# A hybrid attention, recurrence and linear-attention layer on eight cores: heads' outputs in two PSUM banks, cache loads moved, and nine weight splits from GpSimd to VectorE

## The chip, the cores and the metric

The kernel runs on all 8 cores of one Trainium2 chip, as one launch; every core executes the same program on its own rows. The metric is the device time in microseconds of the slowest core. The engines of a core are TensorE (PE in the profile, its weight loads PEld), VectorE (DVE), ScalarE (ACT), GpSimd (POOL) and SyncE (SP, which issues most DMAs here).

## The reference

One layer of a streaming encoder for two groups of requests, one prompt of 512 rows and 8 samples of 16 new rows each with 256 cached ones, all with 1024 columns in f32. Sandwich RMSNorms stand around a mixer with three branches and around a feed-forward part:

```python
xn = rms_norm(x, g); z = xn @ w_in          # split into the inputs of the branches
# A: forgetting attention, 8 heads x 128; logit += c_t - c_s, c = cumsum(log f)
s = q @ k.T * 128 ** -0.5 + cq[..., :, None] - ck[..., None, :]
o = softmax(where(mask, s, -inf)) @ v       # samples: over cached keys and values too
# B: causal conv of width 4, RG-LRU in 8 diagonal blocks, times a gelu gate
# C: gated linear attention, 4 heads, d_k 128, d_v 256
mix = sum_b(sigmoid(gate_b(xn)) * (y_b @ w_branch[b])) @ w_out
x = x + rms_norm(mix)
x = x + rms_norm(relu(rms_norm(x) @ w_up) ** 2 @ w_down)
```

New keys, values, log forget values and the recurrent states are outputs too.

## The kernel before, in words

**Rows and columns.** Each core computes 80 rows of its own (OWN): cores 0 to 3 have 48 prompt rows and two samples of 16, cores 4 to 7 have 80 prompt rows. What a row needs of the rows before it (keys, values, recurrences) a core computes anew over a window of T = 512 columns, of which the last 80 are its own.

**Weights in two parts.** All large products are taken in f32 precision by splitting both sides into a high part that TensorE takes in its fast f32 form and a low part, the rest. The weights are cut into units of 128 x 1024 f32 (512 KB), 184 in all (NU), in the order of the list UNITS, which is written out by hand and is the same for all engines. A unit u goes through four steps: SyncE loads it into a slot of w_raw (9 slots; 8 more, called w_raw_tail, once the last GLA values are computed, when the space of the normed input is free); ScalarE casts it to its high part, w_hi (L858, 5 slots); VectorE subtracts to get the low part, w_lo (L1204, into the raw slot); TensorE takes x_hi * w_hi, x_lo * w_hi and x_hi * w_lo. The semaphores w_hi and w_lo count the units, and SP loads a slot again when TensorE has finished the unit in it. ScalarE and VectorE split up to five units ahead of TensorE: calls of hi_after(unit) and lo_after(unit), strewn through their programs, say how far they go at that point. For 9 units, the list POOL_LO, GpSimd subtracts in place of VectorE (low_part, L444, semaphore pool_lo), so that TensorE looks at two counts: LO_COUNT[u] for VectorE's, and the place in POOL_LO for GpSimd's.

**Three forms of product.** own (L525) applies a unit to the core's 80 rows: 6 matmuls of 512 columns. wide (L537) makes a transposed 128 x 512 block over the whole window: 24 matmuls. values (L547) makes rows of values for the whole window.

**Order of the stages.** First the norm of the window's rows; the forget gates; the first merge gates and queries. Then attention in 4 pairs of heads. In a pair p TensorE does: keys of two heads (wide), values of both, four own units ("fills", columns of the merge gates) among which it turns the probabilities of head h (turn_probs) and multiplies them with the values (times_v, L616 and L618), the same for head h + 1, and then the inputs of two LRU blocks (wide "lx"), an own unit of the LRU gate ("lg") after each, and the small gate matmuls of the block (lru_gates, L646). Four GLA heads follow, filled with the branch projections of A and B ("br"), then the projection of the last branch (BR2), the out projection (OUT), the residual and second norm (x2, L1607 to L1614), the feed-forward part ("up", "dn"), and the last norm.

**What is around the heads' outputs.** times_v(h) sums in PSUM, in OFOX, columns 768 to 847 of the banks A56 (KEYS = 768), whose columns 0 to 767 hold the scores. ScalarE first copies the turned probabilities from PSUM to SBUF (L935), which releases times_v; when its matmuls are done (o_pe) ScalarE copies the high part of the output (fox_out, L939), and VectorE the low part (fox_low, L1308, semaphore yf), which reads OFOX as well. times_v(h) waits for yf >= h, since it writes the same region.

**VectorE's order** is a hand-written list of calls. Among them, in the attention stage, fox_low(h), and then the LRU block: lru_conv (L1383 to L1392) over 512 columns and the scan (L1329, L1330). In the GLA heads L1486 and L1487 write the branch's high and low parts; after each branch product L1363 and L1367 merge it into the sum.

**GpSimd's order** (L436 to L474) is one loop over the pairs: it stores new keys and adds the cached ones (cached_keys), loads the LRU gates' weights (load_gates), loads cached keys and values of a pair (load_cache: CK and VP have two halves, p % 2, and for p >= 2 the load waits for o_pe, until TensorE is done with the pair before the last), stores new values (L464), copies the conv's last columns (conv_tails, L449), and splits one unit in each of pairs 1 to 3. The other six units of POOL_LO it splits after the GLA states are stored.

## Time and profile before

| What | us |
|---|---|
| Three timed runs | 601.77, 601.39, 552.58 |
| Their median | 601.39 |
| The profiled execution's own time | 551.88 |
| Its span, on core 6, the slowest | 550.0 |
| Spans of the eight cores | 546.4 to 550.0 |
| TensorE busy on core 6 | 510.4 (93%) |
| VectorE busy | 404.2 (73%) |
| ScalarE busy | 342.2 (62%) |
| GpSimd busy | 86.6 (16%) |

HBM read is 107.35 MB per core, 200 GB/s in the mean over the span. The profile is of one execution and shows the slowest core; the trace has all eight. A span goes from a core's first instruction to its last, so the execution's own time is a little longer. Busy shares are means over stages with different limits. Numbers such as L1204 are lines of the kernel before; lines are gone in the kernel after, up to 16 of them, so L1204 is L1188 there, L616 is L601 and L1614 is L1598.

### The profile page before, as it was taken

What the parts mean: (1) busy time and instruction counts of PE and PEld (TensorE: products, weight loads), DVE (VectorE), ACT (ScalarE), POOL (GpSimd) and SP (SyncE); (2) the same over time, 40 slices, a digit from 0 to 9 for tenths busy, and PEclk for the clock granted to TensorE, in tenths of its full rate; (3) what the DMA queues carried; (4) which work ended last, traced back from release to release, by engine and by line L of the source; (5) the groups of instructions that cost most, each with busy time, mean ns of one, the idle gap of its engine ahead of it and who ended that gap; (6) DMA issues with size and microseconds to landing.
All of it is one profiled execution on the core that took longest, in us unless ns stands there. A gap on an engine that the chain in (4) does not pass through costs nothing.

```text
span 550.0 us, 7108 instructions; the slowest of 8 cores (546.4 to 550.0 us)
## 1 busy us (share of the span) xinstructions
PE 510.4 (93%) x2658; PEld 384.5 (70%) x2658; DVE 404.2 (73%) x561; ACT 342.2 (62%) x478; POOL 86.6 (16%) x95
## 2 busy tenths in 40 slices
PE   4896996999999989999989999999999969999995
PEld 3573785878777867787757879789796536666663
DVE  3759826596769675967687885774548999999894
ACT  4886623275628471756289774683745649888772
POOL 1532000111032101210210011000003741222000
PEclk9898897999999998999999999999999999999998
DMA  8999843541653172317464386643319999999990
GB/s 232 335 306 256 268 135 111 197 128 51 214 189 114 52 236 76 127 52 226 180 213 141 124 223 171 229 156 114 114 44 324 306 338 349 319 332 342 326 339 26
DMA packets 31030, 110.21 MB, mean 200 GB/s; under 512 B 3872, under 2 KB 4224, under 8 KB 30740
## 3 DMA queue, kind: packets, MB, share of 16 engines
q1 hardware_dynamic: 27972, 99.65, 56.2%
q0 software_dynamic: 3024, 10.10, 6.2%
q8 instruction: 21, 0.34, 0.3%
q14 instruction: 13, 0.11, 0.1%
HBM read 107.35 MB, written 2.39 MB: 200 GB/s over the span
## 4 chain that ended last, share of the span: by engine, by line
PE 57%; DVE 21%; ACT 9%; issue 5%; DVEq 0%; ACTq 0%
PE psum L525 26%; PE psum L537 14%; PE psum L547 9%; DVE w_lo L1204 7%; ACT w_hi L858 3%; DVE small L1297 1%; DVE arena_a L1294 1%; DVE arena_b L1329 1%; PE psum L616 1%; PE psum L646 1%; PE psum L783 1%; DVE arena_b L1324 1%; ACT arena_a L930 1%; ACT L930 1%; ACT arena_b L964 1%
## 5 line engine op out<-in xcount | busy, mean ns | idle before, releaser
L1204 DVE TENSOR_TENSOR w_lo<-w_raw,w_hi 128x1024 fp32r<-128x1024 f32 x139 | 174.5, 1286 | 33.1 <-ACT w_hi L858 28.0
L858 ACT CAST w_hi<-w_raw 128x1024 fp32r<-128x1024 f32 x140 | 143.5, 1049 | 82.9 <-PE psum L537 45.0
L537 PE MATMUL psum<-xn_hi_lo,w_hi 128*128 128x512 f32 x320 | 102.3, 401 | 0.0
L547 PE MATMUL psum<-w_hi,xn_hi_lo 128*128 128x256 f32 x512 | 94.3, 286 | 0.5 <-DVE arena_a L1213 0.4
L547 PEld LDWEIGHTS psum<-w_hi,xn_hi_lo 128*128 128x128 f32 x512 | 80.2, 191 | 2.4 <-DVE arena_a L1213 1.6
L525 PE MATMUL psum<-w_hi,xn_hi_lo 128*80 128x512 f32 x208 | 71.8, 428 | 7.3 <-DVE w_lo L1204 7.2
L547 PE MATMUL psum<-w_lo,xn_hi_lo 128*128 128x256 f32 x256 | 72.4, 283 | 0.0
L537 PEld LDWEIGHTS psum<-xn_hi_lo,w_hi 128*128 128x128 f32 x320 | 60.3, 190 | 16.7 <-issue 4.1
L537 PE MATMUL psum<-xn_hi_lo,w_lo 128*128 128x512 f32 x160 | 63.1, 394 | 0.0
L525 PE MATMUL psum<-w_hi,mix_x_hi_lo 128*80 128x512 f32 x160 | 51.7, 405 | 2.4 <-DVE w_lo L1204 1.3
L525 PEld LDWEIGHTS psum<-w_hi,xn_hi_lo 128*80 128x80 f32 x208 | 31.3, 158 | 26.1 <-issue 8.0
L547 PEld LDWEIGHTS psum<-w_lo,xn_hi_lo 128*128 128x128 f32 x256 | 49.0, 191 | 0.0
L1204 DVE TENSOR_TENSOR w_lo_tail<-w_raw_tail,w_hi 128x1024 fp32r<-128x1024 f32 x36 | 45.7, 1299 | 2.4 <-ACT w_hi L858 1.7
L858 ACT CAST w_hi<-w_raw_tail 128x1024 fp32r<-128x1024 f32 x39 | 40.7, 1052 | 10.2 <-PE psum L525 9.4
L525 PE MATMUL psum<-w_lo,xn_hi_lo 128*80 128x512 f32 x104 | 42.7, 411 | 0.0
L525 PE MATMUL psum<-w_hi,arena_a_r 128*80 128x512 f32 x128 | 39.8, 391 | 0.0
L537 PEld LDWEIGHTS psum<-xn_hi_lo,w_lo 128*128 128x128 f32 x160 | 30.3, 190 | 6.5
L525 PEld LDWEIGHTS psum<-w_hi,mix_x_hi_lo 128*80 128x80 f32 x160 | 23.0, 150 | 15.4 <-DVE w_lo L1204 1.8
L525 PE MATMUL psum<-w_hi,branch_hi_lo 128*80 128x512 f32 x96 | 31.2, 406 | 1.3 <-DVE branch_hi_lo L1487 1.3
L525 PEld LDWEIGHTS psum<-w_hi,arena_a_r 128*80 128x80 f32 x128 | 18.8, 148 | 10.4
L525 PEld LDWEIGHTS psum<-w_lo,xn_hi_lo 128*80 128x80 f32 x104 | 16.3, 157 | 9.4 <-issue 1.6
L930 ACT ACTIVATE arena_a<-arena_a,small 80x768 f32<-80x768 f32 x8 | 7.5, 938 | 23.8 <-DVE small L1298 23.8
(275 smaller groups left out, 761.0 us busy)
## 6 DMA issues: line engine op xcount, KB each, us to landing
w_raw<-in_wu SPq DMA_DIRECT2D x145, 512.0 KB, 5.7
w_raw_tail<-in_wu SPq DMA_DIRECT2D x39, 512.0 KB, 14.1
arena_a<-in_ck POOLq DMA_DIRECT2D x4, 512.0 KB, 7.6
arena_a<-in_vp POOLq DMA_DIRECT2D x4, 512.0 KB, 10.7
arena_b<-in_xt SPq DMA_DIRECT2D x4, 432.0 KB, 10.0
lru_w<-in_wax POOLq DMA_DIRECT2D x8, 128.0 KB, 2.8
arena_a<-in_s POOLq DMA_DIRECT2D x1, 1024.0 KB, 8.1
out_gs_new<-arena_a POOLq DMA_DIRECT2D x1, 1024.0 KB, 10.7
```

The source lines that it names most:

```text
L525: mm = pe.matmul(out, src(2 * i + kk, x), w[:, kk * HALF:(kk + 1) * HALF], start=(i == 0 and kk == 0 and j == 0), stop=(i == parts - 1 and ...
L537: mm = pe.matmul(bank, w_[w][:, k, :], XHL[:, k, x, :], start=(i == 0), stop=(i == len(passes) - 1))
L547: mm = pe.matmul(H2[:, t * 2 * P:(t + 1) * 2 * P], XHL[:, k, x, t * P:(t + 1) * P], w(u + k // 4)[:, (k % 4) * 256:(k % 4 + 1) * 256], sta ...
L616: pe.matmul(OFOX, VN[:, t, cols], PT[:, t * OWN:(t + 1) * OWN], start=(t == 0), stop=False)
L646: mm = pe.matmul(A56[:, i * T:(i + 1) * T], WAX[:, n % 2, i, :], XC[:, n % 2, :], start=True, stop=True)
L783: mm = pe.matmul(out[:, lo_:hi_], SST[:, i, half], GQ[:, lo_:hi_], start=False, stop=(i == NSEG - 1))
L858: act.copy(high(u), raw_of(u)).then_inc(w_hi, 1)
L930: act.activation(S[:, h % 2, :], S[:, h % 2, :], ACT.Exp, bias=so[:, at:at + 1], accum_out=so[:, at + 1:at + 2]).then_inc(p_exp, 1)
L964: act.activation(MM, MM, ACT.Sqrt).then_inc(root_done, 1)
L1204: dve.tensor_tensor(low(u), raw_of(u), high(u).bitcast(F32), ALU.subtract).then_inc(w_lo, 1)
L1294: dve.scalar_tensor_tensor(out=s, in0=A56[0:OWN, 0:KEYS], scalar=DH_SCALE, in1=MASK, op0=ALU.mult, op1=ALU.add).then_inc(s_sb, 1)
L1297: st(dve.tensor_reduce(so[:, at + 2:at + 3], s, AX.X, ALU.max))
```

## The change

It has three parts.

1. OFOX becomes two regions. Even heads keep columns 768 to 847 of A56; odd heads take columns 0 to 79, where scores stood, in the other bank. times_v(h) waits for yf >= h - 1 (from h = 2), so for the head before the last.
2. The cached keys and values of pair 1 are loaded after pair 0's values are stored, and not at the start with those of pair 0. The loads of pairs 2 and 3 move from pairs 0 and 1 to pairs 1 and 2, behind cached_keys.
3. POOL_LO is gone: VectorE splits all units. The 9 units are three of the LRU gate in pairs 1 to 3 (the second lg unit of each pair), two of BR2, three of OUT, and the third of "up" 0. LO_COUNT[u] becomes u + 1, and the semaphore pool_lo goes.

```diff
-POOL_LO = [AT_UNIT[u] for u in (LG_FILL[3], LG_FILL[5], LG_FILL[7])]
-NLO = len(POOL_LO)
-POOL_LO += [AT_UNIT[u] for u in (BR2[3], BR2[6], OUT[1], OUT[4], OUT[7], ("up", 0, 2))]
-LO_COUNT = [sum(v not in POOL_LO for v in range(u + 1)) for u in range(NU)]
...
-        OFOX = A56[:, KEYS:KEYS + OWN]
+        OFOX = [A56[:, KEYS:KEYS + OWN], A56[:, 0:OWN]]
...
             load_cache(0)
-            load_cache(1)
...
-                if p < 2:
-                    load_cache(p + 2)
+                if p in (1, 2):
+                    load_cache(p + 1)
                 pool.wait_ge(vo_sb, p + 1)
                 pool.dma_start(v_d[:, h:h + 2, :], VN[P - OWN:P, NT - 1, :].rearrange("p (h d) -> p h d", d=P)).then_inc(v_stored, 16)
+                if p == 0:
+                    load_cache(1)
...
-                if p > 0:
-                    low_part(POOL_LO[p - 1])
...
-            for u in POOL_LO[NLO:]:
-                low_part(u)
...
-                if u in POOL_LO:
-                    pe.wait_ge(pool_lo, POOL_LO.index(u) + 1)
-                else:
-                    pe.wait_ge(w_lo, LO_COUNT[u])
+                pe.wait_ge(w_lo, u + 1)
...
-                if h > 0:
-                    pe.wait_ge(yf, h)
+                if h > 1:
+                    pe.wait_ge(yf, h - 1)
...
             def lo_first(n):
                 for u in range(split[0], n):
-                    if u not in POOL_LO:
-                        dve.wait_ge(w_hi, u + 1)
-                        dve.tensor_tensor(low(u), raw_of(u), high(u).bitcast(F32), ALU.subtract).then_inc(w_lo, 1)
+                    dve.wait_ge(w_hi, u + 1)
+                    dve.tensor_tensor(low(u), raw_of(u), high(u).bitcast(F32), ALU.subtract).then_inc(w_lo, 1)
                     split[0] = u + 1
```

VectorE's order in pair 1 of attention, from the probabilities of head 3 to the conv of LRU block 2; before:

```order
L1304 TENSOR_SCALAR arena_a<-arena_a,small 80x768 [waits dve_step]
L1204 TENSOR_TENSOR w_lo<-w_raw,w_hi 128x1024 [waits w_hi] x4
L1308 TENSOR_TENSOR branch_hi_lo<-psum,branch_hi_lo 128x80 [waits yf_hi]
L1204 TENSOR_TENSOR w_lo<-w_raw,w_hi 128x1024 [waits w_hi]
L1308 TENSOR_TENSOR branch_hi_lo<-psum,branch_hi_lo 128x80 [waits yf_hi]
L1213 TENSOR_TENSOR arena_b<-psum,rnorm 128x512 [waits xc_done,lc_sb,pe_unit]
L1383 SCALAR_TENSOR_TENSOR conv_fix<-arena_b,cols 128x6 [waits xp_sb]
L1385 TENSOR_SCALAR arena_b<-arena_b,cols 128x512
```

And the same place after the change:

```order
L1288 TENSOR_SCALAR arena_a<-arena_a,small 80x768 [waits dve_step]
L1188 TENSOR_TENSOR w_lo<-w_raw,w_hi 128x1024 [waits w_hi] x5
L1292 TENSOR_TENSOR branch_hi_lo<-psum,branch_hi_lo 128x80 [waits yf_hi]
L1188 TENSOR_TENSOR w_lo<-w_raw,w_hi 128x1024 [waits w_hi]
L1292 TENSOR_TENSOR branch_hi_lo<-psum,branch_hi_lo 128x80 [waits yf_hi]
L1197 TENSOR_TENSOR arena_b<-psum,rnorm 128x512 [waits xc_done,lc_sb,pe_unit]
L1367 SCALAR_TENSOR_TENSOR conv_fix<-arena_b,cols 128x6 [waits xp_sb]
L1369 TENSOR_SCALAR arena_b<-arena_b,cols 128x512
```

One split more stands in front of the first fox_low, behind the other four (the unit that GpSimd split); the rest is as before.

VectorE's order between the merge of branch 1's second half and the first half of x2 (L1574 writes the low part of the mix, L1581 begins the norm's factor); before:

```order
L1363 SCALAR_TENSOR_TENSOR gates<-gates,psum 80x512 [waits pe_unit]
L1367 TENSOR_TENSOR gates<-gates 80x512 [waits br_done]
L1204 TENSOR_TENSOR w_lo_tail<-w_raw_tail,w_hi 128x1024 [waits w_hi] x2
L1574 SCALAR_TENSOR_TENSOR mix_x_hi_lo<-psum,mix_x_hi_lo 128x4x80 [waits mixh_sb]
L1363 SCALAR_TENSOR_TENSOR gates<-gates,psum 80x512 [waits pe_unit]
L1367 TENSOR_TENSOR gates<-gates 80x512 [waits br_done]
L1204 TENSOR_TENSOR w_lo_tail<-w_raw_tail,w_hi 128x1024 [waits w_hi] x2
L1574 SCALAR_TENSOR_TENSOR mix_x_hi_lo<-psum,mix_x_hi_lo 128x4x80 [waits mixh_sb]
L1204 TENSOR_TENSOR w_lo<-w_raw,w_hi 128x1024 [waits w_hi] x3
L1581 TENSOR_SCALAR small<-small 80x1 [waits mo_sq,res_in]
L1605 TENSOR_TENSOR gates<-psum,arena_b 80x512
L1607 TENSOR_TENSOR gates<-gates,arena_b 80x512 [waits mo_done]
```

And after it:

```order
L1347 SCALAR_TENSOR_TENSOR gates<-gates,psum 80x512 [waits pe_unit]
L1351 TENSOR_TENSOR gates<-gates 80x512 [waits br_done]
L1188 TENSOR_TENSOR w_lo_tail<-w_raw_tail,w_hi 128x1024 [waits w_hi] x2
L1558 SCALAR_TENSOR_TENSOR mix_x_hi_lo<-psum,mix_x_hi_lo 128x4x80 [waits mixh_sb]
L1188 TENSOR_TENSOR w_lo_tail<-w_raw_tail,w_hi 128x1024 [waits w_hi]
L1347 SCALAR_TENSOR_TENSOR gates<-gates,psum 80x512 [waits pe_unit]
L1351 TENSOR_TENSOR gates<-gates 80x512 [waits br_done]
L1188 TENSOR_TENSOR w_lo_tail<-w_raw_tail,w_hi 128x1024 [waits w_hi] x2
L1558 SCALAR_TENSOR_TENSOR mix_x_hi_lo<-psum,mix_x_hi_lo 128x4x80 [waits mixh_sb]
L1188 TENSOR_TENSOR w_lo_tail<-w_raw_tail,w_hi 128x1024 [waits w_hi]
L1188 TENSOR_TENSOR w_lo<-w_raw,w_hi 128x1024 [waits w_hi] x4
L1565 TENSOR_SCALAR small<-small 80x1 [waits mo_sq,res_in]
```

Two splits more, then, one behind each write of the mix's low part, and one more before the norm's factor. Ahead of these rows there is one before branch 1's merge and one more behind the last GLA head's output; the sixth stands behind x2.

GpSimd's order from the start of pair 0 (out_k_new, the first row, and out_v_new are the stores of keys and values; lf the log forget values) to the keys of pair 1; before:

```order
L438 TENSOR_TENSOR arena_a<-arena_a 128x256 [waits ck_in0]
L431 DMA lru_w<-in_wax 128x256
L460 DMA out_lf_new<-logf_own 8x80 [waits negc_done]
L402 DMA arena_a<-in_ck 128x1024 [waits o_pe]
L403 DMA arena_a<-in_vp 128x4x256
L464 DMA out_v_new<-arena_a 80x256 [waits vo_sb]
L449 COPY conv_last<-arena_b 128x6 [waits xp_sb] x2
L436 DMA out_k_new<-arena_a 128x80 [waits kh_sb]
L438 TENSOR_TENSOR arena_a<-arena_a 128x256 [waits ck_in1]
```

And after:

```order
L433 TENSOR_TENSOR arena_a<-arena_a 128x256 [waits ck_in0]
L426 DMA lru_w<-in_wax 128x256
L450 DMA out_lf_new<-logf_own 8x80 [waits negc_done]
L454 DMA out_v_new<-arena_a 80x256 [waits vo_sb]
L398 DMA arena_a<-in_ck 128x1024
L399 DMA arena_a<-in_vp 128x4x256
L439 COPY conv_last<-arena_b 128x6 [waits xp_sb] x2
L431 DMA out_k_new<-arena_a 128x80 [waits kh_sb]
L433 TENSOR_TENSOR arena_a<-arena_a 128x256 [waits ck_in1]
```

The two loads that stand here before are pair 2's, with a wait for o_pe; those after are pair 1's, without one. Pair 2's come one pair later, behind its two cached_keys.

## Rows read from the trace of the kernel before

**Rows 1.** Spans and mean granted TensorE clock of each core.

```profile
core 3: 549.1 us, clock 0.975
```

**Rows 2.** TensorE's waits by line and releaser, core 6: sum, count, longest (us).

```profile
PE psum L616 <- DVE branch_hi_lo L1308: 3.8, 3, 1.9
...
PE psum L817 <- DVE arena_b L1614: 2.9, 1, 2.9
PE psum L646 <- DVE arena_b L1392: 1.8, 2, 1.6
...
PE psum L525 <- DVE branch_hi_lo L1487: 1.3, 1, 1.3
```

**Rows 3.** Windows: stretch, length; PE, PEld, DVE, ACT, POOL; PEclk, DMA share, GB/s.

```profile
419.00:455.00 36.00, 29.39 (x129) 18.03 (x127) 32.79 (x39) 22.80 (x32) 20.24 (x6) 0.95 1.00 328
536.00:538.00 2.00, 2.00 (x11) 1.26 (x10) 1.91 (x2) 1.63 (x3) 0.00 (x0) 1.00 0.09 37
```

**Rows 4.** The page's 40 slices: DMA share in tenths, 13.75 us each.

```profile
DMA  8999843541653172317464386643319999999990
```

**Rows 5.** Timeline of TensorE and ScalarE at two odd heads: start, us, instruction, [wait].

```profile
148.15 0.57 ACT L935 COPY arena_a<-psum 128x480 f32<-128x480 f32 x1
...
149.31 1.09 PE L616 MATMUL psum<-arena_a 128*128 128x80 f32 x8 [0.89 <-DVE branch_hi_lo L1308]
...
201.77 0.57 ACT L935 COPY arena_a<-psum 128x480 f32<-128x480 f32 x1
...
203.87 1.09 PE L616 MATMUL psum<-arena_a 128*128 128x80 f32 x8 [1.91 <-DVE branch_hi_lo L1308]
```

**Rows 6.** Chain of waits in order of time: one lx product in two pairs.

```profile
150.85 5.50 PE psum L537 x24
...
205.40 7.12 PE psum L537 x24
```

**Rows 7.** Timeline of GpSimd and VectorE, the convs of three LRU blocks.

```profile
157.30 2.39 POOL L444 TENSOR_TENSOR w_lo<-w_raw,w_hi 128x1024 fp32r<-128x1024 f32 x1
...
157.27 2.71 DVE L1385 TENSOR_SCALAR arena_b<-arena_b,cols 128x512 f32<-128x512 f32 x1
...
167.17 0.54 DVE L1385 TENSOR_SCALAR arena_b<-arena_b,cols 128x512 f32<-128x512 f32 x1
...
267.29 4.66 DVE L1387 SCALAR_TENSOR_TENSOR arena_b<-arena_b,cols 128x512 f32<-128x512 f32 x3
```

**Rows 8.** Timeline of ScalarE, the gates of the last LRU block.

```profile
287.68 0.82 ACT L958 ACTIVATE arena_b<-arena_b,lru_c 128x512 f32<-128x512 f32 x1 [1.07 <-DVE arena_b L1330]
```

**Rows 9.** Timeline of GpSimd and VectorE, 424 to 448.

```profile
429.83 9.83 POOL L444 TENSOR_TENSOR w_lo_tail<-w_raw_tail,w_hi 128x1024 fp32r<-128x1024 f32 x2 [3.35 <-ACT w_hi L858]
...
424.14 2.43 DVE L1486 CAST branch_hi_lo<-arena_a 128x160 fp32r<-128x160 f32 x1
...
437.72 7.49 DVE L1204 TENSOR_TENSOR w_lo<-w_raw,w_hi 128x1024 fp32r<-128x1024 f32 x3
...
445.91 2.10 DVE L1607 TENSOR_TENSOR gates<-gates,arena_b 80x512 f32<-80x512 f32 x1
```

**Rows 10.** Instructions of one line, core 6: least, median, most ns; first to last start.

```profile
L1486 DVE CAST branch_hi_lo<-arena_a x4: 243/244/2431, 338.8 to 424.1; 128x160 fp32r<-128x160 f32 x4
...
L1367 DVE TENSOR_TENSOR gates<-gates x4: 686/771/1317, 392.0 to 433.8; 80x512 f32<-80x512 f32 x4
```

**Rows 11.** Timeline, end of the feed-forward part: casts, last splits, last weights' matmuls.

```profile
533.35 1.05 ACT L858 CAST w_hi<-w_raw_tail 128x1024 fp32r<-128x1024 f32 x1 [0.33 <-DMA w_raw_tail<-in_wu]
...
537.49 1.05 ACT L858 CAST w_hi<-w_raw_tail 128x1024 fp32r<-128x1024 f32 x1 [0.32 <-PE psum L525]
...
536.10 3.70 DVE L1204 TENSOR_TENSOR w_lo_tail<-w_raw_tail,w_hi 128x1024 fp32r<-128x1024 f32 x3 [0.44 <-ACT w_hi L858]
...
542.75 0.62 PE L525 MATMUL psum<-w_hi,arena_a_r 128*80 128x512 f32 x2
```

**Rows 12.** The page's DMA issues: KB each, median us from issue to landing.

```profile
arena_a<-in_vp POOLq DMA_DIRECT2D x4, 512.0 KB, 10.7
```

More of the change, by code:

```diff
@@ L284, in build @@
         dve_step, act_step, consts = sems("dve_step act_step consts")
[L285 to L286 removed]
+        score_consts, y_stored, sq_sum, rown_done, ffo_done, sqo, sso_pe, xon_done, xoh_done, xo_done, sq_ready, ss_pe, rstd_done, xh_done, xl_done = sems(
+            "score_consts y_stored sq_sum rown_done ffo_done sqo sso_pe xon_done xoh_done xo_done sq_ready ss_pe rstd_done xh_done xl_done")
         wsh_done, wsl_done, ffg_pe, ff_act, negc_done, c4_ln, c4_done = sems(
@@ L439, in cached_keys @@
                                    ALU.add).then_inc(kc_sb, 1)
-            def low_part(u):
-                pool.wait_ge(w_hi, u + 1)
-                pool.tensor_tensor(low(u), raw_of(u), high(u).bitcast(F32), ALU.subtract).then_inc(pool_lo, 1)
             def conv_tails(n):
@@ L533, in wide @@
                 w_ = [w.rearrange("p (k n) -> p k n", n=P) for w in (high(u), low(u))]
-                pe.wait_ge(w_lo, LO_COUNT[u])
+                pe.wait_ge(w_lo, u + 1)
                 passes = [(k, x, w) for k in range(KT) for x, w in ((0, 0), (1, 0), (0, 1))]
@@ L542, in values @@
                 u = AT_UNIT[(name, i, 0)]
-                pe.wait_ge(w_lo, LO_COUNT[u + 1])
+                pe.wait_ge(w_lo, u + 2)
                 passes = [(k, x, w) for k in range(KT) for x, w in ((0, high), (1, high), (0, low))]
@@ L611, in times_v @@
                     pe.wait_ge(s_sb, h + 2)
-                if h > 0:
-                    pe.wait_ge(yf, h)
+                if h > 1:
+                    pe.wait_ge(yf, h - 1)
                 cols = slice((h % 2) * P, (h % 2 + 1) * P)
                 for t in range(NT):
-                    pe.matmul(OFOX, VN[:, t, cols], PT[:, t * OWN:(t + 1) * OWN], start=(t == 0), stop=False)
+                    pe.matmul(OFOX[h % 2], VN[:, t, cols], PT[:, t * OWN:(t + 1) * OWN], start=(t == 0), stop=False)
                 for e in range(2):
-                    mm = pe.matmul(OFOX, VP[:, h // 2 % 2, e, cols], PT[:, (NT + e) * OWN:(NT + e + 1) * OWN], start=False,
-                                   stop=(e == 1))
+                    mm = pe.matmul(OFOX[h % 2], VP[:, h // 2 % 2, e, cols], PT[:, (NT + e) * OWN:(NT + e + 1) * OWN],
+                                   start=False, stop=(e == 1))
                 mm.then_inc(o_pe, 1)
@@ L938, in fox_out @@
                 act.wait_ge(o_pe, h + 1)
-                act.copy(YHL[:, h, 0, :], OFOX).then_inc(yf_hi, 1)
+                act.copy(YHL[:, h, 0, :], OFOX[h % 2]).then_inc(yf_hi, 1)
             def gates_out(n):
@@ L1307, in fox_low @@
                 dve.wait_ge(yf_hi, h + 1)
-                dve.tensor_tensor(YHL[:, h, 1, :], OFOX, YHL[:, h, 0, :].bitcast(F32), ALU.subtract).then_inc(yf, 1)
+                dve.tensor_tensor(YHL[:, h, 1, :], OFOX[h % 2], YHL[:, h, 0, :].bitcast(F32), ALU.subtract).then_inc(yf, 1)
             def lru_input(n):
```

2 lines of the change are left out of this document (removed).

## The prediction

> **What bounds the kernel now.** I read the spans of the cores first, then busy time by stretch, then the table of waits, then the timelines of the engines around each long wait. Eight cores run the same program and the slowest sets the time. The profiled execution took 551.88 us, with a span of 550.0 on core 6; what lies around the span is 1.9. The median of the three runs shown, 601.39, belongs to executions of another kind than this one and the run of 552.58; my sum and my forecast are for executions of the profiled kind. Core 3 spans 549.1 [rows 1], so what only core 6 loses is worth no more than the 0.9 between them.
>
> TensorE is busy for 93% of the span: a saving counts only where it shortens one of its waits or raises its clock. Two stages matter. In the attention stage TensorE waits three times for VectorE's fox_low, 3.8 us in all [rows 2]. From 419 to 455, where the last branch and the out projection run, TensorE is busy for 29.4 of 36 us and VectorE for 32.8 [rows 3]: VectorE is the bound there. From there almost to the end the DMA engines are full too (share 1.00 and 328 GB/s in that stretch, nine tenths and more in each slice up to the last, 0.09 from 536 to 538) [rows 3, 4]: the weights of the feed-forward part stream in at their own pace. TensorE's early waits, before the second pair, hang on the gate sums and the first softmax on VectorE and ScalarE, which the change leaves alone.
>
> **Two PSUM regions.** An odd head's times_v no longer waits for fox_low of the head before. Late next are its own turned probabilities (ScalarE, L935). In the first case L935 ends at 148.15 + 0.57 = 148.72; with 0.15 for the hand-over TensorE starts at 148.87 and not at 149.31: 0.44 saved. In the second it ends at 202.34, so 202.49 and not 203.87: 1.38 [rows 5]. The third repeats the first, 0.44. Sum 2.26 of the 3.8; the rest becomes waits on L935. Pair 0 has no such wait and gains nothing.
>
> After the second wait the clock fell: the 24 wide matmuls of lx took 7.12 us and not 5.50 as a pair earlier [rows 6]. If that wait shrinks from 1.91 to about 0.5, this 1.6 should go on core 6, since the first wait (0.89) had no such effect. For the slowest core I count 0.9, the distance to core 3, which may not have paid it. Ends: 0 and 1.6.
>
> **Nine splits from GpSimd to VectorE.** One split (L1204) costs VectorE 3.70 / 3 = 1.2 us [rows 11]; GpSimd needs 2.39 where VectorE lets it run, and 4.9 each in the two that take 9.83 together [rows 7, 9]. While GpSimd splits, VectorE is held: L1385 takes 2.71 and not 0.54 exactly beside the split at 157.30 [rows 7]. So a moved split costs 1.2 and gives back what it held.
>
> Three of the nine are in the attention stage. Each stands in front of fox_low(h), for which TensorE waits no longer, and behind the pair's other splits, which TensorE needs first; after fox_low(h + 1) VectorE waits for lx anyway. So they cost nothing; if that cover were gone, 3 x 1.2 = 3.6. What they give back, about 2.2 each in the convolutions, is off TensorE's path in the first two pairs. In the last pair L1387 x3 takes 4.66, twice an undisturbed trio, and TensorE then waits 1.6 for the last convolution [rows 2, 7]. That wait goes, but the end of this stage is set by ScalarE's chain (the gates of the last LRU block, then the queries, which TensorE needs); in it a wait of 1.07 for the scan on VectorE is what can shrink [rows 8]. Ends: 0 and 1.6; I take 0.8, nearest to that row.
>
> Six are between 417 and the start of the feed-forward part. VectorE was held four times there: L1486 2.43 and not 0.24 (+2.19), L1367 1.32 and not 0.69 (+0.63), three L1204 7.49 and not 3.70 (+3.79), L1607 2.10 and, being of L1367's size, not 0.69 (+1.41) [rows 9 to 11]. Sum 8.0 given back. Of the six splits one falls into an idle stretch of VectorE before it merges branch 1, four lie on its path before the first half of x2 (L1614), 4 x 1.2 = 4.8, the sixth behind it. So L1614 comes 8.0 - 4.8 = 3.2 earlier, and with two short idle spots of VectorE filled (0.8 together) 4.0. TensorE's side of it: its wait of 1.3 for the last GLA head (L1487) goes, since L1486 now ends before it asks; the wait of 2.9 for L1614 keeps its length and starts 4.0 earlier [rows 2]. The sixth split delays the second norm and with it the first square on GpSimd, about 0.5. That leaves 3.5. Ends: -6.0 (rival B) and 4.0.
>
> Does it last to the end? Only if the weights are there. Near the end one cast already waits for the DMA (533.35), while the last one, at 537.49, waits for TensorE [rows 11]. The stream ends between 536.2 (0.09 of 2 us) and 537, so the last cast can start about 0.6 earlier; the last split then ends at 539.2 and not at 539.8, and TensorE, which takes the last weights at 542.75, can do so 3.0 + 0.6 = 3.6 earlier. What is saved before the stream starts moves the stream too (it starts when the last GLA values free their slots); what is saved behind that is capped at 3.6. With a little friction: 3.4.
>
> The Trainium skill (DMA: Bandwidth & Descriptors, section Where 436 GB/s comes from) puts one core's share of HBM at about 358 GB/s. By that a stream at 328 could still gain a tenth of its time, as an estimate, and the cap would not bind; by the row it does. The sum differs by 0.1.
>
> **The cache loads.** Pair 1's load moves from the start of the kernel to after pair 0's values; those of pairs 2 and 3 follow the keys of the pair before. One load takes 10.7 us to land [rows 12], and a pair lasts about 54 (149.31 to 203.87 [rows 5]); most of one lies between issue and first reader. I cost it at nothing: in the early stretch it relieves the DMA, but TensorE waits there for VectorE's order. Ends: nothing, since no TensorE wait there is on a transfer, and +10.7, if a pair's cache came a whole load late. The store of pair 0's values no longer sits behind the wait on o_pe; nobody waited for it.
>
> **Sum.** 551.9 - 2.26 - 0.9 - 0.8 - 3.4 = 544.5 us, or -1.3%.
>
> **Rivals.**
> A, the forecast: 544.5, own range 541 to 547.
>
> B, VectorE pays and gets nothing back (the slower side). Place: 419 to 455, VectorE at 91%. If the long L1204, L1607 and L1486 are not GpSimd's doing but come with the full DMA engines of that stretch, five splits add 5 x 1.2 = 6.0 to the bound engine: 551.9 - 2.26 - 0.9 + 6.0 = 554.7. It decides once less than 2.8 of the 8.0 comes back. For it: DMA share 1.00 just there. Against: at 157 VectorE is held in the same way, and from the start of GpSimd's split to its end.
>
> C, the weight stream takes all of the later gain: 551.9 - 2.26 - 0.9 - 0.8 = 547.9. For it: a cast is already released by the DMA at 533. Against: the 3.0 us between the last split and its use. The Trainium skill (SBUF — State Buffer, section A bandwidth-pool intuition that's wrong) calls HBM almost always the end-to-end bottleneck; the trace bears it out only for the last few weights.
>
> D, more comes back: the stream ends softer, the wait for the last convolution and a further spell at the lower clock go too: 551.9 - 2.26 - 1.6 - 1.6 - 4.0 - 1.6 = 540.8.
>
> E, the second region does nothing, because times_v waits for ScalarE as long: 551.9 - 0.8 - 3.4 = 547.7. Against: L935 ended before fox_low each time.
>
> **How the numbers follow.** A 0.53, C 0.14, E 0.05, D 0.18, B 0.10. The range goes from 540.5 to 549.5: A, C and E, and most of D; B is left out. Two per cent, about what a measurement of this kernel can tell from no change, is 11 us: faster than 540.9 needs the better half of D and a tail of A, 0.14; slower than 562.9 needs a cache load that comes too late, 0.03; the rest, 0.83, lies within.
>
> **What would show it.** Right: no TensorE wait on fox_low but waits of about 0.5 on L935 at the odd heads; L1385 at 0.54 and L1486 at 0.24 everywhere; the first L1614 about 9 us earlier on core 6 (2.3 + 1.6 + 0.8 + 4.0); more casts released by the DMA in the last 50 us. Wrong: long L1204 without GpSimd beside them (B); TensorE waiting over 3 us in sum for the last weights (C); a TensorE or VectorE wait on cached keys or values in pairs 1 to 3.

## The result, and the profile after

The changed kernel takes 547.96 us (median of 4 runs, 546.96 to 548.53), 0.9908 of the kernel before (95% interval 0.988 to 0.9935): 5.0 us less than the 552.58 and 553.34 of before, where 7.4 were forecast. The runs of before are of two kinds, so their median of 577.37 compares with nothing; the ratio sets like beside like. Timed again later, each time beside the kernel before on the same chip, the change gave 0.9848 (0.9833 to 0.9863; 545.26 us), 0.9884 (0.9855 to 0.9912; 545.32) and 0.9813 (0.9778 to 0.9847; 546.32). What it is worth depends on the chip, and the experiments show a part of the reason.

The spans of three cores of the changed kernel:

```profile
core 0: 538.6 us, clock 0.985
...
core 3: 545.0 us, clock 0.979
...
core 6: 542.1 us, clock 0.980
```

Core 6, the slowest before, is 7.9 us shorter, core 3 only 4.1 [rows 1]. TensorE's waits on core 6, where those of [rows 2] were:

```profile
PE psum L601 <- ACT arena_a L920: 4.8, 4, 3.6
PE psum L802 <- DVE arena_b L1598: 3.7, 1, 3.7
...
PE psum L545 <- ACT arena_a L866: 1.2, 1, 1.2
...
PE psum L631 <- DVE arena_b L1376: 0.3, 1, 0.3
```

No wait for fox_low is left. Its place is taken by L920, ScalarE's copy of the turned probabilities: 3.6 of its 4.8 us belong to the first softmax, 1.2 to three odd heads. The waits for the convolutions (L1376, before L1392) have gone from 1.8 to 0.3, the one for the last GLA head altogether. The wait for x2 (L1598, before L1614) did not keep its length, though the prediction had it so: 3.7 for 2.9. The wait for L866, the copy of the GLA queries, has grown to 1.2; before, where the copy is L881, it was 0.6. The odd heads in the timeline of ScalarE and TensorE [rows 5]:

```profile
145.14 0.56 ACT L920 COPY arena_a<-psum 128x480 f32<-128x480 f32 x1
...
145.76 1.12 PE L601 MATMUL psum<-arena_a 128*128 128x80 f32 x8 [0.41 <-ACT arena_a L920]
...
197.88 0.57 ACT L920 COPY arena_a<-psum 128x480 f32<-128x480 f32 x1
...
198.50 1.12 PE L601 MATMUL psum<-arena_a 128*128 128x80 f32 x8 [0.37 <-ACT arena_a L920]
```

And the two lx products behind them, in the chain of waits [rows 6]:

```profile
147.32 5.49 PE psum L522 x24
...
200.06 5.51 PE psum L522 x24
```

The 7.12 us are gone with the wait of 1.91. Now the lines that GpSimd's splits had held up on VectorE, least, median and most ns [rows 7, 9, 10]:

```profile
L1369 DVE TENSOR_SCALAR arena_b<-arena_b,cols x8: 534/539/544, 101.4 to 267.3; 128x512 f32<-128x512 f32 x8
...
L1371 DVE SCALAR_TENSOR_TENSOR arena_b<-arena_b,cols x24: 750/752/753, 102.0 to 269.4; 128x512 f32<-128x512 f32 x24
...
L1470 DVE CAST branch_hi_lo<-arena_a x4: 243/243/245, 329.8 to 415.2; 128x160 fp32r<-128x160 f32 x4
...
L1351 DVE TENSOR_TENSOR gates<-gates x4: 686/688/690, 383.0 to 424.0; 80x512 f32<-80x512 f32 x4
...
L1591 DVE TENSOR_TENSOR gates<-gates,arena_b x1: 686/686/686, 435.5 to 435.5; 80x512 f32<-80x512 f32 x1
```

Every one runs at its shortest time, with the DMA engines as full as before. The late stretch [rows 3] and the end of the stream, core 6:

```profile
411.00:447.00 36.00, 31.56 (x135) 19.94 (x134) 32.36 (x47) 23.81 (x36) 0.00 (x0) 0.91 1.00 312
...
530.00:532.00 2.00, 1.70 (x9) 0.89 (x8) 1.27 (x2) 1.67 (x2) 0.00 (x0) 1.00 0.17 70
```

VectorE does 47 instructions in less time than 39 took. x2 begins at 437.5 on core 6:

```profile
L1598 DVE SCALAR_TENSOR_TENSOR arena_b<-gates,small,arena_b x2: 475/478/481, 437.5 to 437.9; 80x256 f32<-80x256 f32 x2
```

In the kernel before, the same line on the same core:

```profile
L1614 DVE SCALAR_TENSOR_TENSOR arena_b<-gates,small,arena_b x2: 475/478/481, 449.4 to 449.8; 80x256 f32<-80x256 f32 x2
```

That is 11.9 us earlier (9 were forecast; another 3.0 this core was ahead by the end of pair 0 already), yet the core ends only 7.9 earlier. So something takes 4 us back in the last 100. ScalarE's casts of the tail slots name it: busy time and mean, then the idle time ahead of them and what ended it. Before, on core 6:

```profile
L858 ACT CAST w_hi<-w_raw_tail 128x1024 fp32r<-128x1024 f32 x39 | 40.7, 1052 | 10.2 <-PE psum L525 9.4 <-DMA w_raw_tail<-in_wu 0.7
```

After, on core 6:

```profile
L843 ACT CAST w_hi<-w_raw_tail 128x1024 fp32r<-128x1024 f32 x39 | 40.5, 1049 | 11.9 <-DMA w_raw_tail<-in_wu 8.9 <-PE psum L510 2.7
```

Before, a cast waited until TensorE freed a slot of w_hi; after, it waits until the weights have landed. At the very end, by the timeline of ScalarE, VectorE and TensorE [rows 11]:

```profile
532.11 1.05 ACT L843 CAST w_hi<-w_raw_tail 128x1024 fp32r<-128x1024 f32 x1 [0.18 <-DMA w_raw_tail<-in_wu]
...
530.65 3.76 DVE L1188 TENSOR_TENSOR w_lo_tail<-w_raw_tail,w_hi 128x1024 fp32r<-128x1024 f32 x3 [0.73 <-ACT w_hi L843]
...
535.48 0.62 PE L510 MATMUL psum<-w_hi,arena_a_r 128*80 128x512 f32 x2
```

The last cast is released by the DMA, the last split ends at 534.41, and TensorE uses it 1.1 later, not 3.0.

To compare whole kernels, I took the end of six units' matmuls from the records of each of the eight cores, and of the DMA packets the last one that carries weights. A number is the mean over the cores of how much more has been gained on the kernel before (its first profile) by the end of that stage; "stream" is the time from the last GLA values to the last weight packet, "slack" from there to the last matmul, and the last column the time, summed, that the core with most of it ran at a granted clock of 0.81.

```
                      pair 0  pairs  to GLA   to end  to     to last  sum   stream  slack  0.81
                              1 - 3  values   of out  up 1   matmul
before                                                                      127.4   7.3     0
changed, first         -0.2    4.3    1.5      3.3    -0.8   -3.3     4.7   130.9   4.7     0
changed, e11           -0.4    4.3    1.5      3.1    -0.2   -2.1     6.1   128.6   5.4    50
changed, e13           -0.1    4.3    1.5      3.6    -0.5   -1.7     7.1   128.7   4.7     0
changed, e17           -0.3    3.8    1.5      3.6    -0.2   -1.5     6.9   127.6   5.3    42
e1 banks               -0.3    3.2   -0.2      0.0    -0.2   -1.2     1.3   127.7   8.5    46
e2 splits              -0.3   -7.5    0.8      3.7     0.2   -1.6    -4.8   127.6   4.9    61
e3 caches              -1.0   -0.2    0.4      0.0     0.0   -1.2    -2.1   128.6   7.4    30
e4 late on GpSimd      -0.2    3.8    1.5      0.0     0.3   -1.3     4.2   128.2   7.5    46
e14 the same           -0.4    4.3    1.5      0.0     0.4    0.0     5.8   127.6   6.7     0
e9 late only           -0.5   -0.2    0.3      3.1     0.3   -2.0     1.0   128.0   5.3    30
e15 changed, half      0.2     4.3    1.5      3.7     0.2    0.0     9.9   110.1  20.8     0
e16 e14, half         -0.3     4.3    1.5      0.0     0.2    0.0     5.7   114.7  19.8     0
e12 states             -0.2    4.3    1.5      3.2     0.5   -2.3     7.0   125.3   8.0    49
e18 the same            0.8    3.7    1.5      3.3     0.6   -1.5     8.4   125.5   6.8    48
e10 e4 with states     -0.2    4.3    1.5      0.0     0.0   -2.2     3.4   124.7  12.2    33
e8 query               -0.5    4.2   -2.4      3.3     0.6   -2.7     2.6   126.9   6.6    46
```

Each row is one execution, and the kernel before, which all rows are compared with, is one execution on one chip, with a mean span of 547.9 over its cores. In the timed runs of before the mean span is 548.1 on the chip of e13 to e16, but 549.4 to 550.7 on the others. So the sums of rows with 0.81 in the last column are too low by some 1.5 to 2.8 us; e1 and e3, which change nothing late, show -1.2 behind up 1. Where it matters, mean spans of timed runs on one chip are given beside them.

### The profile page after: what moved, and what is told of

Read it like the earlier page. It is cut to its first block, busy times and chain, and to the rows that moved or that the text cites. A ratio compares the mean times of both kernels' runs of the same rounds, so it can differ in the third digit from the quotient of the medians.

```text
span 545.0 us, 7107 instructions; the slowest of 8 cores (538.6 to 545.0 us)
## 1 busy us (share of the span) xinstructions
PE 511.1 (94%) x2658; PEld 382.5 (70%) x2658; DVE 400.5 (73%) x570; ACT 341.2 (63%) x478; POOL 55.1 (10%) x86
## 4 chain that ended last, share of the span: by engine, by line
PE 54%; DVE 14%; ACT 10%; DMA 7%; issue 7%; POOL 1%; DVEq 0%; ACTq 0%; POOLq 0%
PE psum L510 22%; PE psum L522 14%; PE psum L532 11%; ACT w_hi L843 5%; DMA w_raw<-in_wu 4%; DMA w_raw_tail<-in_wu 4%; DVE w_lo L1188 3%; DVE small L1281 1%; DVE arena_a L1278 1%; DVE arena_b L1313 1%; PE psum L631 1%; PE psum L601 1%; POOL arena_b L479 1%; PE psum L768 1%; DVE arena_b L1308 1%
## 5 line engine op out<-in xcount | busy, mean ns | idle before, releaser
L1188 DVE TENSOR_TENSOR w_lo<-w_raw,w_hi 128x1024 fp32r<-128x1024 f32 x145 | 179.2, 1263 | 38.5 <-ACT w_hi L843 33.5
L522 PE MATMUL psum<-xn_hi_lo,w_hi 128*128 128x512 f32 x320 | 101.1, 397 | 0.0
L510 PE MATMUL psum<-w_hi,xn_hi_lo 128*80 128x512 f32 x208 | 73.6, 437 | 6.5 <-DVE w_lo L1188 6.4
L1188 DVE TENSOR_TENSOR w_lo_tail<-w_raw_tail,w_hi 128x1024 fp32r<-128x1024 f32 x39 | 49.0, 1281 | 5.8 <-ACT w_hi L843 5.4
```

The lines of the kernel that those rows point to most:

```text
L510: mm = pe.matmul(out, src(2 * i + kk, x), w[:, kk * HALF:(kk + 1) * HALF], start=(i == 0 and kk == 0 and j == 0), stop=(i == parts - 1 and ...
L522: mm = pe.matmul(bank, w_[w][:, k, :], XHL[:, k, x, :], start=(i == 0), stop=(i == len(passes) - 1))
L1188: dve.tensor_tensor(low(u), raw_of(u), high(u).bitcast(F32), ALU.subtract).then_inc(w_lo, 1)
```

## The experiments

Two theories were put against each other. Theory 1: from the last GLA values on, the stream of weights sets the end; what is gained before that is kept, what is gained behind it is lost to the stream, in full or in part. Theory 2: every gain reaches the end, and the shortfall comes from somewhere else.

### The three parts, each alone on the kernel before

e1, the two regions alone:

```diff
-        OFOX = A56[:, KEYS:KEYS + OWN]
+        OFOX = [A56[:, KEYS:KEYS + OWN], A56[:, 0:OWN]]
...
-                if h > 0:
-                    pe.wait_ge(yf, h)
+                if h > 1:
+                    pe.wait_ge(yf, h - 1)
```

> The kernel before with the two PSUM regions alone. Theory 1 (the weight stream sets the end: what is gained before the last GLA values, when the stream starts, is kept, what is gained behind them is lost to it): the waits for fox_low and the spell at half clock after the second of them go, some 4.0 us of the 4.3 that the changed kernel gains between pair 1 and pair 3, all before the stream; 549.0 us, ratio 0.993. Theory 2 (each part's gain reaches the end, and the changed kernel loses some 3 us at another place than the stream): 549.0 as well, since nothing is gained late here; its stream then takes as long as the stream of before (127 us from the last GLA values to the last weight packet) and not the 131 of the changed kernel. Theory 3 (the second region does little): 552 to 553.

Measured: 0.9999 (0.9977 to 1.0021), in number what theory 3 had. By the stages it gained its 3.2 us in pairs 1 to 3, and over the runs compared the mean span of the eight cores fell from 549.4 to 546.1. But the time is that of the slowest core:

```profile
core 0: 547.7 us, clock 0.976
...
core 6: 552.3 us, clock 0.965
```

Windows of that core 6 (columns as in [rows 3]):

```profile
65.60:80.80 15.20, 15.20 (x102) 13.62 (x101) 3.48 (x6) 3.42 (x6) 0.00 (x0) 0.81 0.40 125
113.00:128.00 15.00, 15.00 (x54) 10.99 (x53) 10.67 (x18) 11.10 (x14) 2.53 (x5) 0.81 0.29 93
...
463.00:478.00 15.00, 15.00 (x67) 9.94 (x66) 13.30 (x13) 11.41 (x15) 2.99 (x2) 0.82 1.00 335
```

Three stretches of 15 us at a granted clock of 0.81, a level that neither of the first two profiles has. Over the runs compared, cores 0 to 5 are 3.7 to 5.1 us shorter than before and cores 6 and 7 level within 1 us, at mean granted clocks of 0.966 and 0.969 and not 0.973 and 0.972. Two cores were held back, so the metric shows nothing. The regions are worth some 3 us in the mean span, and nothing in the time on this chip.

e2, all nine splits moved, with one region:

```diff
-POOL_LO = [AT_UNIT[u] for u in (LG_FILL[3], LG_FILL[5], LG_FILL[7])]
-NLO = len(POOL_LO)
-POOL_LO += [AT_UNIT[u] for u in (BR2[3], BR2[6], OUT[1], OUT[4], OUT[7], ("up", 0, 2))]
+NLO, POOL_LO = 0, []
...
-                if p > 0:
-                    low_part(POOL_LO[p - 1])
```

> The kernel before with all nine splits on VectorE, one region, caches as before. L1385, L1486, L1367 and L1607 at 0.54, 0.24, 0.69, 0.69 us everywhere. Theory 1: 1.2 us gained before the stream, 3.3 by the end of the out projection; of the 3.3 at most the slack between the last weight packet and the last matmul (7.3 in the mean over the cores, 4.6 where the stream sets the end) is kept, 549 to 552 us. Theory 2: all of it, 4.5 us, 548.5. Rival (VectorE pays): over 553.

Measured: 1.0125 (1.0105 to 1.0144), 560.61 us: both theories missed. The number lies where the rival had it (over 553), but not for the rival's reason: the late gain of 3.7 is there, and it is pairs 1 to 3 that lose 7.5. TensorE's wait for fox_low in this kernel, and its lx products in the chain of waits, core 3:

```profile
PE psum L612 <- DVE branch_hi_lo L1304: 7.2, 3, 3.0
```

```profile
150.27 6.18 PE psum L533 x24
...
206.30 7.12 PE psum L533 x24
...
262.99 6.15 PE psum L533 x24
```

Each moved split stands in front of a fox_low for which TensorE waits here: 3.8 have become 7.2, about 3 x 1.2 more. And after each of the three waits the granted clock of this core is 0.5 for 3.4 us, where before it shows no such spell here (7.12, 6.18 and 6.15 for what takes 5.5). So the three early splits are free only because the second region took that wait off fox_low. The parts do not add: alone they measure 0.9999, 1.0125 and, next, 0.9999; together 0.98 to 0.99.

e3, the cache loads alone:

```diff
-            load_cache(1)
...
-                if p < 2:
-                    load_cache(p + 2)
+                if p in (1, 2):
+                    load_cache(p + 1)
...
+                if p == 0:
+                    load_cache(1)
```

> The kernel before with the cache loads moved alone. Theories 1 and 2: no change, 552 to 554 us, ratio 0.998 to 1.002, no wait on ck_in or on cached values in pairs 1 to 3. Rival (the move itself costs or gives over 1 us, through transfers that meet others): outside that.

Measured: 0.9999 (0.998 to 1.0019). As expected.

### The late splits

e4, the changed kernel with the six late splits on GpSimd, and e9, the kernel before with only these six on VectorE:

```diff
+NLO = 0
+POOL_LO = [AT_UNIT[u] for u in (BR2[3], BR2[6], OUT[1], OUT[4], OUT[7], ("up", 0, 2))]
```

> The changed kernel with the six late splits (behind 417) back on GpSimd; regions, caches and the three early splits as changed. At the end of the out projection some 3.3 us behind the changed kernel, relative to the last GLA values. Theory 1: the stream swallows this, 548.0 us, within 1 us of the changed kernel's 548.0, ratio 0.991. Theory 2: 3.3 later, 551.3, ratio 0.997. If the stream takes 127 us from the last GLA values here and 131 in the changed kernel, the moved splits themselves slow it.

Measured: 0.9916 (0.99 to 0.9932), the same as the changed kernel's first 0.9908, though the whole 3.3 us up to the end of out are missing. That spoke for theory 1, but the two were not timed side by side.

```diff
-POOL_LO += [AT_UNIT[u] for u in (BR2[3], BR2[6], OUT[1], OUT[4], OUT[7], ("up", 0, 2))]
...
-            for u in POOL_LO[NLO:]:
-                low_part(u)
```

> The kernel before with the six late splits alone moved to VectorE (the three of the attention stage stay on GpSimd, one region, caches as before). No change up to the last GLA values; 3.3 to 3.8 us gained between there and the end of the out projection. Theory 1 (the stream): at the end only the slack of before between the last weight packet and the last matmul is left of it (7 us in the mean, 4.6 where the stream sets the end): 0.5 to 2.5 us, ratio 0.995 to 0.999. Theory 2 (all gains add): 3.5 us, ratio 0.9935. Rival (VectorE pays): ratio over 1.002.

Measured: 0.9963 (0.9948 to 0.9978), 2.0 us, as theory 1 has it. But the mean span of the timed runs falls by 3.4 (550.2 to 546.8), which is theory 2's number. So in the mean over the cores the late gain lasts on this chip, and the slowest core keeps 2.0 of it; five of the eight cores in the profile end within 5.2 us of their last weight packet. VectorE does not pay. Between the theories this run does not decide.

### The stream

e5 and e6, the kernel before and the changed one with half the bytes of each weight unit from up 1 on:

```diff
+                if u >= LIGHT:
+                    sp.dma_start(raw_of(u)[:, 0:HALF], wu_d[u][:, 0:HALF]).then_inc(raw_in[SLOT[u]], 16)
+                else:
                     sp.dma_start(raw_of(u), wu_d[u]).then_inc(raw_in[SLOT[u]], 16)
...
+            return (high(u).rearrange("p (a b) -> p a b", b=HALF),
+                    raw_of(u)[:, 0:HALF].unsqueeze(1).broadcast_to((P, 2, HALF)))
```

> The kernel before with half the bytes of each weight unit from the second unit group of up (up 1) on: SyncE loads 128x512 and not 128x1024, ScalarE casts the half twice in one instruction of the same size, VectorE subtracts the high part from itself at the same size. The second halves and the low parts of those weights are left out of the result. Theory 1: the stream no longer bounds here; before had slack of 2.7 in the mean over the cores, so what light weights give is what TensorE lost to late weights: 1 to 3 us, 550 to 552. Theory 2: no change, 553.

> The changed kernel with the same half loads from up 1 on (the same part left out). Theory 1: the gain of 8 us that stands at the end of up 1 reaches the end: 8 us below the light kernel before, and 3 to 5 below the changed kernel, 543 to 545 us. Theory 2 (the loss of 3 us in the last 40 is not the stream): 5 us below the light kernel before, 547 to 548.

Measured on one chip: 551.31 and 543.01 us, 0.9934 (0.9914 to 0.9955) and 0.9784 (0.9768 to 0.9801) of the kernel before. Without a full stream the change is worth 8.3 us, as theory 1 has it. Windows of the feed-forward part show the mechanism; the changed kernel, core 3:

```profile
510.00:520.00 10.00, 9.76 (x40) 5.29 (x39) 8.03 (x9) 7.49 (x9) 0.00 (x0) 1.00 0.99 326
520.00:530.00 10.00, 9.21 (x37) 4.73 (x36) 7.69 (x7) 5.99 (x7) 0.00 (x0) 1.00 0.97 315
```

The changed kernel with half loads (e15, below), core 3:

```profile
510.00:520.00 10.00, 10.00 (x46) 6.39 (x44) 9.39 (x10) 7.85 (x8) 0.00 (x0) 1.00 0.00 0
520.00:530.00 10.00, 10.00 (x44) 6.17 (x42) 4.81 (x4) 3.26 (x4) 0.00 (x0) 1.00 0.00 1
```

At full clock in both, TensorE starts 77 matmuls in 20 us where it could start 90.

Then four kernels on one chip whose records show no level of 0.81: the changed kernel and e4 again, each with whole and with half loads.

> The changed kernel a third time, for this chip. Ratio 0.985 to 0.9935, as in the two measurements so far.

> The changed kernel with the six late splits on GpSimd, beside the changed kernel on one chip. Theory 1 (the stream takes most of what the late splits give): 0 to 2 us above the changed kernel. Theory 2: 3.3 to 3.8 above it, all that stands at the end of the out projection.

> The changed kernel with half loads from up 1 on (second halves and low parts of those weights left out), beside the changed kernel on one chip. Theory 1: 3 to 5 us below the changed kernel where its stream bounds (4.5 us from the last packet to the last matmul), less where the clock level of 0.81 bounds its late stage; ratio 0.978 to 0.981. Theory 2: no distance.

> Half loads from up 1 on and the six late splits on GpSimd. Theory 1: 3 to 4 us above the changed kernel with half loads, since nothing hides the late splits any more; a wider distance than with whole loads. Theory 2: the same distance as with whole loads.

Measured: 545.32, 546.11, 543.11 and 545.74 us, four runs each. With whole loads the late splits are worth 0.8, with half loads 2.6; by the mean spans of the timed runs 0.9 (542.0 less 541.1) and 3.5 (542.3 less 538.8). e14 and e16, which ask for the last weights later, hardly differ: there the stream binds little. That is theory 1, with one correction: the stream takes not all but some three quarters of the late gain. By the times alone e16 stays below its 3 to 4. e15 misses its ratio (0.9849, 0.9808 to 0.989; few runs of before make it wide) and its distance: 2.2 below the changed kernel, not 3 to 5.

### Relieving the stream

e7, the changed kernel with the GLA states stored head by head, three of four before the stream is at its full rate; e10 the same on e4; e11 and e12 the changed kernel and e7 again, e17 and e18 once more:

```diff
+            def store_state(h):
+                pool.wait_ge(gs_done, h + 1)
+                pool.dma_start(gs_d[:, :, h, :], S0[:, :, h, :]).then_inc(gs_stored, 16)
...
-            pool.wait_ge(gs_done, GLA_H)
-            pool.dma_start(gs_d, S0).then_inc(gs_stored, 16)
+            for h in range(1, GLA_H):
+                store_state(h)
```

> The changed kernel with the GLA states stored head by head as each is done (three of four before the weight stream is at its full rate), not 1 MB in one transfer 10 to 20 us behind the last GLA values. Theory 1: 0.79 MB leave the stream's way, at 0.33 MB per us 2.4 us: the last weight packet and the end come 2 to 2.4 earlier, 545.6 to 546, ratio 0.987. Theory 2: no change, 548.0.

Measured: 0.9835 (0.9809 to 0.986), 546.2 us, with no changed kernel on that chip to compare.

> States stored head by head, the six late splits on GpSimd, all else as changed. Theory 1: with 0.79 MB out of the stream's way the stream no longer hides the late splits, so this is slower than the same with the late splits on VectorE, by 2 to 3 us in the mean over the cores; and about as fast as the kernel without the state edit (late splits on GpSimd, ratio 0.9916), since there the stream had 2 us of slack. Theory 2: as fast as the one with the late splits on VectorE.

> The changed kernel once more, beside the other three on one chip. Both theories: ratio 0.988 to 0.9935 as measured first. Its stream from the last GLA values to the last weight packet: 131 us as in its first profile if the late splits on VectorE lengthen it; 127 to 128 as in the kernels with the late splits on GpSimd if that was this one execution.

> The changed kernel with the states stored head by head, once more, beside the changed kernel on the same chip. Theory 1: 2.4 to 5 us below the changed kernel (its profile showed a stream of 125 us, 6 less than the 131 of the changed kernel on another chip). Theory 2, or another chip being all of it: no difference.

Measured on one chip: e10 548.28 (0.9903), e11 545.26 (0.9848), e12 545.79 (0.9852). In e12 the stream is shorter than in e11, 125.3 for 128.6 us, and no core ends within 5.2 us of its last packet; the time is the same, where theory 1 had 2.4 to 5 less. Six to eight cores of these kernels run long at 0.81 behind the out projection. Core 2 of e11:

```profile
420.00:439.60 19.60, 17.70 (x74) 11.37 (x72) 18.23 (x24) 13.66 (x18) 0.00 (x0) 0.81 1.00 314
453.00:469.00 16.00, 16.00 (x71) 10.61 (x69) 15.22 (x14) 12.35 (x16) 2.53 (x2) 0.81 1.01 344
```

The clock may have taken what the stream gave up, since in e12 no core hangs on the stream at the end. That is not shown: over the timed runs both kernels have the same mean granted clock, 0.971. Nor did the stream bind all of e11 here (its slack is up to 8.2 us on core 3). With a relieved stream the late splits are worth 2.5 us (e10 against e12; 3.1 by the mean spans), which theory 1 had at 2 to 3. But e9, with the store as before, has 2.0 and 3.4 on the same chip, so the relieved stream need not be the reason.

> The changed kernel, for this chip. Ratio 0.985 to 0.991, as in the three measurements of it so far.

> The changed kernel with the states stored head by head. Theory 1: where no level of 0.81 shows in the records, 1.5 to 2.4 us below the changed kernel (0.79 MB less in the stream, at 0.33 MB per us); where it shows, the distance shrinks to nothing, as before. Theory 2 (the stream doesn't matter): no distance on either kind of chip.

Measured on one chip: 546.32 (0.9813, 0.9778 to 0.9847) and 544.46 (0.9786, 0.9744 to 0.9827). The states' early store is ahead by 1.9 us here, 1.1 by the mean spans, and by none on the other chip, with intervals that overlap: at most a small gain, not a shown one. The level of 0.81 shows on both chips (up to 48 us on a core here), so it is not what tells the two apart, which theory 1 had expected.

### A wait moved

e8, the changed kernel with the copy of the GLA queries, L866, ahead of two casts:

```diff
+            scaled_out(GQN, ("gq",), gqn_sb)
             hi_after(("gq", 3))
-            scaled_out(GQN, ("gq",), gqn_sb)
```

> The changed kernel with ScalarE's copy of the GLA queries (L866) ahead of the two casts that stand before it. The wait of 1.2 us before the queries are turned, at 285, goes, and with it, if that wait brought it, the spell at half clock that all eight cores show there (3.4 us, about 1.6 us lost): 2 to 2.6 us earlier at the last GLA values. Theory 1: this is before the stream, so it is kept: 545.5 to 546.5, ratio 0.988. Rival (the spell moves to the next short wait, or the casts come late): 547 to 548.

Measured: 0.9925 (0.99 to 0.9951), 551.08 us: the rival's side, and slower than its 547 to 548. TensorE's waits in the GLA part, core 5:

```profile
PE psum L532 <- DVE arena_a L1197: 2.2, 1, 2.2
PE psum L768 <- DVE arena_a L1522: 0.6, 1, 0.6
```

The wait of 1.2 is gone, and 2.2 stand one step later, on VectorE's key (L1197). The spell at half clock came all the same on six cores, and a second one, three times as long, a hundred us on, behind the 0.6 us for L1522, which the changed kernel waits too, without such a spell:

```profile
380.00:390.20 10.20, 10.20 (x24) 6.69 (x23) 4.01 (x5) 6.69 (x10) 0.00 (x0) 0.50 0.21 73
```

Twenty-four matmuls where the changed kernel's core 5, in the same window, has 44 at a clock of 1.00. Six of the eight cores show it, the changed kernel's none. What brought it is open.

## Why the prediction was right or wrong

**Two regions: right, and a little undersized.** The wait on fox_low became one on L935 (now L920) of 0.4 at the odd heads (0.5 forecast); saved are 3.8 less 1.2, 2.6 for the forecast 2.26. In e1 the two cores that had no spell behind the second wait gained 2.5 in pairs 1 to 3.

**The clock after the second wait: right in kind, the term was too small.** It was counted at 0.9, the distance of core 6 to core 3, as if core 3 were a floor. Six of the eight cores had the spell, and core 3 had another one, at 385, which the changed kernel lacks too. Core 1 had neither. The whole 1.6 came back on the six: in e1 cores 0, 2, 4 and 5 gain 4.0 to 4.1 in pairs 1 to 3, cores 1 and 3 gain 2.5. With all parts in, pairs 1 to 3 give 4.6 to 4.8 on the six cores and 3.1 to 3.2 on the two, 4.3 in the mean for the forecast 3.2. A core that lacks a loss is no bound on what its repair brings, when it has one of its own.

**Three early splits at no cost: right, and it is the second region that pays.** "If that cover were gone, 3 x 1.2 = 3.6" held as a wait (3.8 to 7.2 in e2), but left out the spells at half clock behind all three, so the price was 6.0 to 7.7 on six cores, and more on the two that ran long at 0.81 (7.5 in the mean).

**The last convolution: 1.2 for 0.8.** Up to the last GLA values seven cores gain 1.1 to 1.2 and core 3 gains 4.1, since its spell at 385 went too; hence the 1.5 of the mean. The wait for the convolution went; 0.6 of it came back as a longer wait for L866, and all eight cores now show a granted clock of 0.5 there, at 285.

**Six late splits: right, a little oversized.** 3.5 was forecast between the last GLA values and up; by the end of out 3.3 (first profile) and 3.6 (e13) are there, and none in e4 and e14, where GpSimd keeps these splits. By the end of up 1 it is 2.5 and 3.1: the wait for x2 is 0.8 longer on core 6 of the first profile, and the spell at half clock behind it lasts 6.8 us on five of its cores, before on one. That VectorE's instructions are no longer held is what the rows show. The Trainium skill (SBUF — State Buffer, section Who interferes with whom) says that a VectorE copy, cast or tensor_scalar in a two-port mode and GpSimd take one shared port pair in turn, each for a whole instruction; the rows agree: L1385 (a tensor_scalar) with 2.71 and L1486 (a cast) with 2.43 beside a split [rows 7, 9], 0.54 and 0.24 in every instance after.

**"Does it last to the end?": this step failed.** The forecast let 3.4 of the 3.5 through; on the chip of e13 and e14 0.8 came through, and in the first profile the feed-forward part lost 3.3. It read two things off core 6 alone: 3.0 us between the last split and its use, raised to a cap of 3.6, which over the cores is a slack of 7.3 less the 4.7 that remain when the stream ends last, 2.6; and a stream that shifts as a whole with its start. From the last GLA values to the last packet the stream took 127.4 us before, 130.9 in the first profile after and 128.7 in e13. What reaches the end is, by the way the table is made, the gain at the last GLA values, plus the slack given up, less what the stream took longer: 5.6 + 2.6 - 3.5 = 4.7, and for e13 5.7 + 2.6 - 1.3 = 7.0 (7.1 measured). The first loss is the cap itself, and e2 shows it nearly alone: its stream is as long as before's (127.6), and of 3.9 gained late by the end of up 1, 2.3 are left (a part of this may be its chip's). The second is the longer stream, and its cause stays open. That the change brings it is not shown: e17, the changed kernel too, has 127.6, and kernels with the late splits on GpSimd have 127.6 to 128.6. The forecast came near by luck: the terms ahead of the stream were 1.6 us larger than it said.

How much of the late gain is kept differs between chips. On the chip of e9 to e12, where the granted clock shows 0.81, the late splits alone take 3.4 off the mean span, and the changed kernel 9.0; on the chip of e13 it takes 7.1, from two runs of before. It may be that TensorE, running slower there, leaves the stream more slack, so that the stream takes less; no run tests it.

**The cache loads at nothing: right** (e3).

**The rivals.** C, the stream takes all of the later gain, comes closest to the first measurement; that its 547.9 meets the 547.96 is luck, since its early terms were too small as well and the late stage lost more than it had gained. On the chip of e13 to e16 the stream takes three quarters. C's own sign, TensorE waiting over 3 us in sum for the last weights, did not show: from 455 on TensorE's table of waits has 0.6 to 1.4 us a core for split weights, while this stage lost 3.3. The loss shows in matmuls per stretch and in the releaser of the casts. B fell with e9 and with L1351, L1470 and L1591. E fell with the odd heads' waits. D's spells did not go.

The Trainium skill (SBUF — State Buffer, section A bandwidth-pool intuition that's wrong) calls HBM almost always the end-to-end bottleneck. Here the trace bears that out for the last 100 us of the first profile after (on core 3 the DMA share is 0.97 to 1.01 from 455 to 530, at 314 to 338 GB/s, and every core ends within 5 us of its last packet), and so for more than the last few weights to which the prediction held it. Whether HBM or the DMA engines set that rate no run shows.

## What to carry to other kernels

When a stretch that runs at the DMA's pace stands at the end, sum the gains ahead of it and behind it apart: the first are kept, the second are worth at most the slack between the last transfer and its use, taken over all cores, as long as the stretch itself does not change. Look at what ends the idle time of the first engine behind the transfers: when its releaser changes from the consumer to the DMA, as it did here, the slack has been spent. And time the parts together as well as alone: a part that only costs (e2) can be free once another has taken the wait away.

## What was not expected of the hardware

A short wait can cost its own length again: after waits of 1.2 to 3.0 us on TensorE (the second odd head before, L866 after, the three odd heads in e2) the granted clock was 0.5 for 3.4 us in most cores, and products of 5.5 us took 6.2 to 7.1. Length alone does not decide it: in the kernel before, the wait of 1.6 for the last convolution has no such spell behind it on any core.

On four chips the records show a granted clock of 0.81 in stretches of 3 to 22 us, on two neighbouring cores together, most of them from 420 on, up to 61 us in sum on one core (e2); on the chip of e13 to e16, in e5 and in the first two profiles, there are none. It hid the 3 us of e1.
